# Memory keys and values as three one-pass products of split parts, in both layers

### Which function is being tuned?

```python
for l in range(DEPTH):                       # 2 layers, D_MODEL = 1024
    y = token_mixer(rms_norm(xp, ...), ...)  # [A | B | C] = h @ w_in; attention, retention, convolution; @ w_out
    xp = xp + y
    ...
    mk, mv = memory_kv(mem_prompt, wx_k[l], wx_v[l])   # (256 x 1024) @ (1024 x 1024), twice
    xp = xp + cross_attention(rms_norm(xp, ...), mk, mv, wx_q[l], wx_o[l])
    ...
    xp = xp + channel_mixer(...)             # dense SwiGLU, then 8 experts
```

### Which lines change?

The memory is turned in each layer, and its high part (ScalarE) and low part (VectorE) are kept instead of the raw values. The slabs of `wx_k` and `wx_v` are split as those of `w_in` and `w_out` are. The low part of the memory lies where the values' result will be written, so GpSimd copies it elsewhere before ScalarE writes the first half of the values. The split of the last projection slab moves from tap 48 to tap 54 of the convolution.

```diff
-            if l == 0 and c in (3, 4):
+            if c in (3, 4):
                 for j in (2 * c - 6, 2 * c - 5):
-                    one(("memT", j), "a")
+                    one(("memT", l, j), "v")
...
+        memT_parts = [cut(memT_r[:, :], k=KC), cut(mem_kv_r[:, 0:KC * NMEM], k=KC)]
+        memT_low_kept = cut(arena_r[:, cw_at:cw_at + KC * NMEM], k=KC)
...
+            def memory_half(key, l, c, g, left):
+
+                wt = mix_slab(l, (KEYS if key == "mk" else VALUES) + 2 * c + g)
+                for t in range(2):
+                    b = begin(key, l, c, t) if g == 0 else bank[BANK[key, l, c, t][0]]
+                    for k in range(4 * g, 4 * g + 4):
+                        ins = matmul3(b[:, :], [q[:, k, t * P:(t + 1) * P] for q in left], [q[:, k - 4 * g, :] for q in wt],
+                                      k == 0, k == KC - 1)
+                    if g:
+                        end(ins, key, l, c, t)
...
-                wait_emptied(pe, "memT", 3)
+                wait_emptied(pe, "memT", l, 3)
                 for c in range(2):
-                    product(("mk", l), "wx_k", lambda k, t: memT[:, k, t * P:(t + 1) * P], halves, 512, 2, c,)
+                    for g in range(2):
+                        memory_half("mk", l, c, g, memT_parts)
...
-                memory_values(0)
+                for g in range(2):
+                    memory_half("mv", l, 0, g, memT_parts)
...
+                pe.wait_ge(s_lowkept, l + 1)
                 for g in range(2):
...
+                    memory_half("mv", l, 1, g, [memT_parts[0], memT_low_kept])
...
# ScalarE
                     copy(ktA[:, n % 4, :, :],
                          bank[BANK[("ktA", l, n)][0]][:, :].rearrange("p (k n) -> p k n", k=2), "ktA", l, n)
+                    if n in (5, 7):
+                        mix_high(act, l, VALUES + (n == 7))
                 exp_prompt()
                 for r in range(4):
                     exp_sample(r)
+                act.wait_ge(s_lowkept, l + 1)
                 memory_rows("mv", mv, 0)
...
# VectorE
-                between = {12: 7, 17: 8, 30: 9, 35: 10, 48: 11}
+                between = {12: 7, 17: 8, 30: 9, 35: 10, 54: 11}
+
+                def memory_low(j):
+                    dve.wait_ge(s_mpart, 4 * l + j + 1)
+                    at_ = (slice(None), slice(2 * j, 2 * j + 2), slice(None))
+                    st.emptied(V.tensor_tensor(memT_parts[1][at_], bank[BANK[("memT", l, j)][0]][:, :].rearrange(
+                        "p (k n) -> p k n", k=2), memT_parts[0][at_].bitcast(F32), ALU.subtract), "memT", l, j)
...
+                        if k * CW + j in (33, 52):
+                            for q in range(2):
+                                memory_low(2 * (k * CW + j > 33) + q)
...
                 st.settle()
+                for j in range(4):
+                    mix_low(dve, l, KEYS + j)
...
+                    if r >= 2:
+                        mix_low(dve, l, VALUES + r - 2)
...
+                mix_low(dve, l, VALUES + 2)
...
-                mix_low(dve, l, MIX)
+                mix_low(dve, l, VALUES + 3)
                 for k in range(2):
                     turned(k, ("ocT", l, k), 6 + k)
+                mix_low(dve, l, MIX)
                 mix_low(dve, l, MIX + 1)
...
# GpSimd
                     st.did(G.tensor_tensor(lnr[:, t:t + 1], lnr[:, t:t + 1], minus_half[:, 0:1], ALU.pow), s_cln)
+                st.did(G.tensor_copy(memT_low_kept, memT_parts[1].bitcast(F32)), s_lowkept)
```

More of the change, by code:

```diff
@@ L437, in hybrid_encoder @@
         memT_ = sb("memT", KC * NMEM)
-        memT = memT_[:, :].rearrange("p (k n) -> p k n", k=KC)
+        memT_at = nc.sbuf_base - 4 * KC * NMEM
         mem_kv = sb("mem_kv", 4 * D)
@@ L510, in hybrid_encoder @@
         svals = ktA.rearrange("p n b k -> p (n b k)")[:, BH * BV:BH * BV + 512]
+        cw_at = m.at
         cw = cut(m.take(2 * 32), b=2)
@@ L540, in hybrid_encoder @@
         mem_kv_r = nc.alloc_sbuf_tensor_at("mem_kv_low_parts", [P, 4 * D], F32R, offset=mem_kv_at)
+        memT_r = nc.alloc_sbuf_tensor_at("memT_parts", [P, KC * NMEM], F32R, offset=memT_at)
         ring_r = nc.alloc_sbuf_tensor_at("ring_low_parts", [P, R * SLAB], F32R, offset=ring_at)
@@ L574, in hybrid_encoder @@
         relx = arena[:, end_a + 2 * D:end_a + 2 * D + RLEN]
-        slots3 = [at0 + j * SLAB for j in range(3)]
-        mix_high_at = [slots3[m % 3] for m in range(2 * len(IN_CHUNKS) + 2)] + [2 * NT * D, 2 * NT * D - SLAB]
+        slots4 = [at0 + j * SLAB for j in range(4)]
+        in_features = (features_r, 0), (features_r, 2 * TOK)
+        mix_high_at = [(arena_r, slots4[j]) for j in (0, 1, 2, 0, 1, 2, 0, 1, 2, 0, 1, 3, 0, 2, 1, 3)] + [
+            in_features[0], (arena_r, at0 + SLAB + 2 * SLAB // 4), in_features[1]] + [
+            (arena_r, slots4[j]) for j in (0, 1, 2)] + [(arena_r, 2 * NT * D), (arena_r, 2 * NT * D - SLAB)]
+        memT_parts = [cut(memT_r[:, :], k=KC), cut(mem_kv_r[:, 0:KC * NMEM], k=KC)]
+        memT_low_kept = cut(arena_r[:, cw_at:cw_at + KC * NMEM], k=KC)
         gnt = rtmp
@@ L621, in hybrid_encoder @@
         s_mopart = sem("mix_result_high_part_ready")
+        s_mpart = sem("memory_high_part_ready")
+        s_lowkept = sem("memory_low_part_kept")
         s_relr = sem("rel_rows_in")
@@ L952, in sample_values @@
             return out
-        MIX = 2 * len(IN_CHUNKS)
-        MIX_SLABS = [[s for s, sl in enumerate(SLABS) if sl[0] in ("w_in", "w_out") and sl[2][0] == l] for l in range(DEPTH)]
+        KEYS = 2 * len(IN_CHUNKS)
+        VALUES, MIX = KEYS + 4, KEYS + 8
+        MIX_SLABS = [[s for s, sl in enumerate(SLABS) if sl[0] in ("w_in", "wx_k", "wx_v", "w_out") and sl[2][0] == l]
+                     for l in range(DEPTH)]
         PER_LAYER = len(MIX_SLABS[0])
@@ L961, in mix_parts @@
             w, at_ = 4 * SLABS[s][2][4], (s % R) * SLAB
-            high = arena_r[:, mix_high_at[m]:mix_high_at[m] + w]
-            return ring[:, at_:at_ + w], high, ring_r[:, at_:at_ + w]
+            where, high_at = mix_high_at[m]
+            return ring[:, at_:at_ + w], where[:, high_at:high_at + w], ring_r[:, at_:at_ + w]
         def mix_high(act, l, m):
@@ L968, in mix_high @@
             act.wait_ge(slab_in[s % R], 16 * (s // R + 1))
[L969 to L972, removed]
+            if m < KEYS - 1:
+                if m >= 3:
+                    wait_filled(act, *SLABS[MIX_SLABS[l][m - 3]][3])
+            elif m < MIX + 2:
+                free = {KEYS - 1: ("memT", l, 3), KEYS: ("in", l, 4, NT - 1), KEYS + 1: ("in", l, 4, NT - 1), KEYS + 2: ("in", l, 5, 0),
+                        KEYS + 3: ("in", l, 5, NT - 1), VALUES: ("in", l, 5, NT - 1), VALUES + 1: ("mk", l, 1, 1),
+                        VALUES + 2: ("mv", l, 0, 1), VALUES + 3: ("oB", l, NT - 1), MIX: ("oB", l, NT - 1),
+                        MIX + 1: ("nsS", l, BH - 1)}
+                wait_filled(act, *free[m])
             nc.scalar.activation(high, raw, ACT.Copy).then_inc(s_mhigh, 1)
@@ L1111, in mix_product @@
                             end(ins, *key, c, t)
[L1113 to L1128, removed]
-            halves = [(0, 4), (4, 4)]
+            halves = [(0, 4), (4, 4)]
+            def memory_half(key, l, c, g, left):
[7 more added lines that the diff above has]
+                        end(ins, key, l, c, t)
             def first_chunk(key, l, w, n):
@@ L1317, in _ @@
                 for c, (c0, w) in enumerate(IN_CHUNKS):
-                    if l == 0 and c in (3, 4):
-                        pe.wait_ge(s_mem, 16)
+                    if c in (3, 4):
+                        pe.wait_ge(s_mem, 16 * (l + 1))
                         for j in (2 * c - 6, 2 * c - 5):
-                            b = begin("memT", j)
+                            b = begin("memT", l, j)
                             for k in range(2):
@@ L1325, in _ @@
                                                memtok[:, t, (2 * j + k) * P:(2 * j + k + 1) * P])
-                            end(ins, "memT", j)
+                            end(ins, "memT", l, j)
                     if c == 0:
@@ L1350, in _ @@
                             end(ins, "uT", l, k)
-                def memory_values(c):
-                    product(("mv", l), "wx_v", lambda k, t: memT[:, k, t * P:(t + 1) * P], halves, 512, 2, c)
-                wait_emptied(pe, "memT", 3)
+                wait_emptied(pe, "memT", l, 3)
                 for c in range(2):
-                    product(("mk", l), "wx_k", lambda k, t: memT[:, k, t * P:(t + 1) * P], halves, 512, 2, c,)
+                    for g in range(2):
+                        memory_half("mk", l, c, g, memT_parts)
                 for t in range(NT):
@@ L1815, in in_chunk @@
                         copy(proj[:, t, c0:c0 + w], bank[BANK[("in", l, c, t)][0]][:, 0:w], "in", l, c, t)
-                        if c and t != 1 and 2 * c + 3 + t // 2 < MIX:
-                            mix_high(act, l, 2 * c + 3 + t // 2)
```

(20 more changed lines are left out.)

### What does the profiler show before the change?

The page is one execution under the profiler, slowest core; times in us unless marked ns, Lnnn a source line. Parts: engine busy times, 40 slices in busy tenths (PEclk is TensorE's granted clock), DMA queues, the critical chain, the costliest instruction groups (busy, mean ns, idle before and its releaser), DMA issues.

```text
span 1636.5 us, 21412 instructions
## 1 busy us (share of the span) xinstructions
PE 1522.8 (93%) x7995; PEld 1257.5 (77%) x7995; DVE 1003.6 (61%) x1304; ACT 739.5 (45%) x897; POOL 163.5 (10%) x270
## 2 busy tenths in 40 slices
PE   5989999977999999899999998959999999999996
PEld 4875677756998899688657776748888888888885
DVE  3592654344434334339546534357999999999996
ACT  3423433433333333242253334226767676776663
POOL 2361200000000000132402000010000000000001
PEclk9999999998999999999999999959999999999998
DMA  6825454292434334252554617278999999999992
GB/s 229 250 95 188 155 170 141 80 359 90 149 124 139 117 103 141 103 159 91 176 178 147 212 62 279 101 289 283 348 342 365 341 331 347 343 367 339 332 343 93
DMA packets 176576, 347.72 MB, mean 212 GB/s; under 512 B 7114, under 2 KB 48348, under 8 KB 176240
## 3 DMA queue, kind: packets, MB, share of 16 engines
q1 hardware_dynamic: 162224, 316.17, 55.7%
q0 software_dynamic: 5936, 19.92, 3.7%
q10 hardware_dynamic: 8352, 10.75, 1.9%
HBM read 335.20 MB, written 13.48 MB: 213 GB/s over the span
## 4 chain that ended last, share of the span: by engine, by line
PE 82%; DVE 8%; DMA 5%; ACT 3%; issue 1%; POOL 1%; SPq 0%; DVEq 0%; ACTq 0%; POOLq 0%
PE bank L1162 21%; PE bank L1163 21%; PE bank L1164 21%; PE bank L1124 5%; PE bank L1088 5%; DVE arena L2343 2%; DMA ring<-in_cache_mem_k 2%; PE bank L1544 2%; DVE arena L2345 1%; DVE ring_low_parts L978 1%; DMA ring<-in_cache_mem_v 1%; DMA out_new_mem_k_prompt<-arena 1%; ACT arena L1735 1%; PE bank L1596 1%; PE bank L1665 1%; PE bank L1296 1%
## 5 line engine op out<-in xcount | busy, mean ns | idle before, releaser
L1162 PE MATMUL bank<-arena_parts,features_parts 128*128 128x512 f32 (+2 forms) x1056 | 406.6, 385 | 17.7 <-DVE ring_low_parts L978 9.7
L1164 PE MATMUL bank<-arena_parts 128*128 128x512 f32 (+1 forms) x928 | 359.6, 388 | 0.0
L808 ACT ACTIVATE arena_parts<-ring 128x2048 fp32r<-128x2048 f32 (+1 forms) x116 | 199.2, 1756 | 117.3 <-PE bank L1164 117.3
L1163 PE MATMUL bank<-ring_low_parts,features_parts 128*128 128x512 f32 (+2 forms) x664 | 250.2, 377 | 0.0
L1162 PEld LDWEIGHTS bank<-arena_parts,features_parts 128*128 128x128 f32 x1056 | 201.7, 191 | 55.6 <-issue 12.7
L1163 PE MATMUL bank<-arena_parts 128*128 128x384 f32 (+1 forms) x594 | 212.5, 358 | 0.0
L1164 PEld LDWEIGHTS bank<-arena_parts 128*128 128x128 f32 x928 | 176.9, 191 | 35.7
L1735 ACT ACTIVATE arena<-bank 128x512 f32<-128x512 f32 (+3 forms) x160 | 85.2, 568 | 229.1 <-PE bank L1164 138.2
L1164 PE MATMUL bank<-arena_parts,features_parts 128*128 128x512 f32 (+1 forms) x480 | 179.3, 374 | 0.0
L813 DVE TENSOR_TENSOR ring_low_parts<-ring,arena_parts 128x2048 fp32r<-128x2048 f32 (+1 forms) x80 | 164.3, 2085 | 9.1 <-ACT arena_parts L808 9.1
L813 DVE TENSOR_TENSOR arena_parts<-ring,arena_parts 128x2048 fp32r<-128x2048 f32 (+1 forms) x36 | 75.7, 2113 | 130.0 <-ACT arena_parts L808 130.0
(11 more groups left out here) (298 smaller groups left out, 2215.0 us busy)
## 6 DMA issues: line engine op xcount, KB each, us to landing
ring<-in_w_in SPq DMA_DIRECT2D x20, 1024.0 KB, 7.5
ring<-in_moe_w_gate SPq DMA_DIRECT2D x20, 1024.0 KB, 7.1
ring<-in_moe_w_up SPq DMA_DIRECT2D x20, 1024.0 KB, 9.0
mem_kv<-in_moe_w_gate SPq DMA_DIRECT2D x20, 1024.0 KB, 8.3
arena<-in_moe_w_up SPq DMA_DIRECT2D x20, 1024.0 KB, 8.2
arena<-in_moe_w_down SPq DMA_DIRECT2D x20, 1024.0 KB, 5.1
ring<-in_cache_mem_k SPq DMA_DIRECT2D x16, 1024.0 KB, 7.1
ring<-in_cache_mem_v SPq DMA_DIRECT2D x16, 1024.0 KB, 8.3
```

Source lines behind the costliest of these rows:

```text
L808: nc.scalar.activation(self.part(s, 0), self.raw(s), ACT.Copy).then_inc(self.high, 1)
L1162: nc.tensor.matmul(out, left[0], right[0], start=start, stop=False)
L1163: nc.tensor.matmul(out, left[0], right[1], start=False, stop=False)
L1164: return nc.tensor.matmul(out, left[1], right[0], start=False, stop=stop)
```

### What were the times without the change?

| what | before |
|---|---|
| time, median of 3 runs | 1637.05 us (1637.03 to 1643.08) |
| the profiled execution, its time | 1638.39 us |
| the profiled execution, its span | 1636.5 us |
| TensorE (PE) busy | 1522.8 us, 93% |
| VectorE (DVE) busy | 1003.6 us, 61% |
| ScalarE (ACT) busy | 739.5 us, 45% |
| GpSimd (POOL) busy | 163.5 us, 10% |
| chain that ended last: PE, DVE, DMA, ACT | 82%, 8%, 5%, 3% |

### Did it help?

New time over old: 1.0188, so slower.

| | before | after |
|---|---|---|
| time, median | 1638.03 us | 1670.55 us (1668.5 to 1672.64) |
| ratio to before, 95% interval | | 1.0188 [1.0170, 1.0206] |
| span of the profiled execution | 1636.5 us | 1667.2 us |

The account below looks back on a forecast made before the run. TensorE was taken to bound the kernel almost everywhere, with VectorE beside it in each layer's mixer convolution. Losses of 6 + 4 + 10 - 2 = 18 us led to 1653 us, a little below that sum, range 1638 to 1666 us.

Parts of the forecast that it names:

- The direction: Whole kernel: claimed to become slower, chance 0.67, against 0.13 for faster and 0.2 for within 0.5%.
- the main mechanism: Keys and values: TensorE's products get cheaper, but it does not find its operands ready and waits for other engines.
- the second half of the values: Later half of each layer's value products: claimed to return about 1 us per layer, -2 in the sum.
- Price of the products: Key products: 0.86 us each in float32, 0.69 us as three one-pass products of 0.23 us, 0.17 us saved on each.
- Keys: Key products: first slab's low part waits for VectorE after the convolution; loss of 6 us in layer 1, 4 in layer 0.
- First half of the values: Before the attention product: ScalarE's copies queue behind GpSimd's copy of the low parts; loss of 5 us per layer.
- My 4 us: GpSimd's copy of the memory's low part: some 4 us, estimated from four times the 1.04 us of 512 columns.
- my own sum: Whole kernel: 6 + 4 + 10 - 2 = 18 us of loss, with the likeliest time a little below it.

### Why was the prediction wrong?

The direction and the main mechanism were right, the size was not: I forecast 18 us of loss, wrote 1653 us and a range up to 1666 us, and the kernel took 1670.55 us against 1638.03 us. The largest part of what was missing is a term with the wrong sign, the second half of the values.

**Main cause.** TensorE's products became cheaper, but their operands are now made by other engines in a row that TensorE waits for. With the low parts of six slabs per layer and GpSimd's copy left out, and TensorE's own instructions unchanged, the kernel took 1637.05 us, ratio 0.9986 [0.9969, 1.0003] to the kernel before: the whole loss goes with those steps. Of the 33.1 us between the profiled spans of that run and of the changed kernel, 22.6 us are TensorE's idle time, and 10.5 us are the same products at a lower clock.

**Price of the products: right.** I counted 0.86 us for a float32 product and three times 0.23 us in the new form. With no wait ahead of them, the keys of layer 0 took 21.8 us where the float32 keys took 27.48 us. The Trainium skill ("FP8 and Floating Point Precision", TensorE Precision Notes) has true float32 as four passes of the array. The trace comes near that, 0.86 us against 0.23 us for one pass, a factor of 3.7.

**Keys: right in mechanism and nearly in size.** I had the first key slab of layer 1 ready only after the convolution, at 804 us, and the end of the keys 6 us late in layer 1 and 4 us in layer 0. Layer 1 began 15.3 us later than before; apart from that the keys began at 804.6 us and ended 7.1 us late, and in layer 0 3.9 us late. The store of the keys in layer 0 added 1.5 us (9.51 instead of 8.04 us). With the low parts of the key slabs alone left out the kernel took 1661.12 us, with the keys back as float32 products 1660.21 us.

**First half of the values: right in sum, not in its parts.** I forecast 5 us per layer, from a copy of 4 us by GpSimd, behind its normalisation steps, on the way to the attention product. The stage lost 4.6 and 4.2 us, but the copy took only 1.89 us. The rest is the wait for its start, with ScalarE idle for 7.17 us until it ended, and the attention product behind that wait, at a median of 631 ns per matmul against 378 ns before. Without the copy the kernel took 1663.59 us, and the stage from the scores to the cached values took 30.5 and 30.4 us, close to the 30.2 and 31.4 us before the change. That the sum came out is partly luck: the copy was counted at twice its length, and nothing was counted for slower products. My 4 us came from a two-input operation, 1.04 us for 512 columns or 2.0 ns a column; the copy took 0.92 ns a column. The Trainium skill ("GPSIMD Engine Reference", 4.1 Engine selection) has two-input elementwise work about twice as slow there as on VectorE and one-input work roughly at line rate. The trace agrees as far as one input takes half the time of two.

**Second half of the values: the step that failed.** "The second half of the values returns about 1 us per layer" had the wrong sign. That stage lost 2.1 and 3.5 us, 5.6 us in all instead of a gain of 2 us. The forecast gave no working for it. The cheaper products alone save 2.7 us in such a half by its own prices, so it left at most 1.7 us for two splits that take 4.5 us. These are not hidden: from 206.49 to 228.08 us VectorE, with short steps of GpSimd between, is the chain. It does the group normalisation of retention, three tiles in a row, with both splits (2.29 and 2.21 us) in that row, and the second slab of the values waits for the second split, TensorE idle for 3.45 us. The next products behind that wait came at 0.43 us instead of 0.23 us, at a granted clock of 0.50. With these two splits left out the kernel took 1655.33 us, 15.2 us less than the changed one, the largest gain of a single omission.

**Left out of the sum.** Between the layers, in work that the change doesn't touch, 3.3 us were lost. The second pass through the feed-forward ran at a granted clock of 0.98 instead of 1.00 and took 138 instead of 136 us; its own waits were not longer. It was no single execution: over the whole span the mean granted clock was 0.957 to 0.961 in the four runs of the changed kernel, and 0.966 to 0.971 in 13 runs of the kernel before. What sets the clock lower so far from the change no run isolates. The last stage of the span added 0.5 us.

Sum by stages: keys 12.5, first half 8.8, second half 5.6, the unchanged stretches 3.8, together 30.7 us, against my 10, 10, -2 and 0. Of the 12.7 us between the two sums, 7.6 us are the second half of the values. I also put the likeliest time below my own sum, for no reason taken from a row; the sum itself, added to the time before, would have given 1655 us, still some 15 us short.

**What stays open.** Even with those low parts and the copy left out the kernel is no faster than before, though its products are cheaper. In that run TensorE still waits ahead of the keys, 8.6 us in layer 0 and 2.2 us in layer 1 for the first two subtractions on the memory, and 1.6 and 4.0 us for the split of the last projection slab, which had moved from tap 48 to tap 54; before the change it waited only for that split, 4.5 and 0.3 us. In the run with float32 keys and the split back at tap 48 the wait for the split is gone and the one for the subtractions stays (6.9 and 2.2 us). That run also left out the splits of the key slabs, so what the move and the subtractions cost the whole kernel is not shown. ScalarE's high parts, the two splits of the values' first half and the second making of the memory were not left out alone either.

### What carries over to other kernels?

A cheaper form of a product pays only where its operands are made by an engine with time to spare in that very stage. VectorE was busy for 61% of the span before, but at the convolution in layer 0 it had no gap (40 of 40 us from 84 to 124 us), and the splits placed behind it moved TensorE's start. So for each new preparation step, look up which engine is the chain in the stage where it runs, and count it at full length; hiding it is what has to be shown. And check stages in which TensorE's chain looks closed: in the second half of the values TensorE was the chain before, and VectorE busy for only 18.9 of the 28 us from 194 to 222 us, yet its steps there wait for each other and for GpSimd, and with 4.5 us more it took over.

### What did the runs show of the hardware?

After a wait of 4.28 us in layer 0 TensorE's 512-column one-pass products came at 0.43 us each, at a granted clock of 0.50 (1.2 GHz), and some 4 us later at 0.23 us, at a granted clock of 1.00 (2.4 GHz); with the low parts and the copy left out the wait was gone, and they came at 0.23 us from the first one. So this gap was paid for twice: the gap itself, and the slower products behind it. In layer 1, after a wait of 2.77 us, the second product already came at 0.23 us. The clock also differed in a stretch far from the change: the granted clock of the second feed-forward pass was 0.98 in the changed kernel and 1.00 in the kernel before, for the same work. A difference of some 3 us between two kernels is therefore looked for in the granted clock first, before it is put down to the edit.
